# First token half used ahead of the second half's transposes; five low parts made by GpSimd; the third block's program inside the branch

## The edit

Four things change. (1) After f1, f2 and f3 TensorE no longer turns both halves and meets the others: the stage by halves turns a half right before it uses it, so the matmuls of tt = 0 stand ahead of the transposes of tt = 1; t1 does the same. (2) In mk the two halves are turned after the second and the third tile instead of both after the second, and ScalarE evicts all of mk. (3) GpSimd makes the low part of the second tile of misc, rva and sva, and of both tiles of t1. (4) The third block's program stands in both arms of the branch, behind the experts; the meeting behind the experts is gone, and VectorE's last scatter-adds are put between the steps of the normalisation.

```diff
+POOLED = [1 + min(n for n, q in enumerate(SEQ) if q[0] == name) for name in ("misc", "rva", "sva")] + [E1, E1 + 1]
...
         def split_tile(L, n):
 
+            if L.kind == "V" and n in POOLED:
+                return
...
             for tt in range(2):
+                pe_turn_half(T_, ("x", j), X if j < 7 else XN, tt, ("norm", j, tt) if j < 7 else ("xn", tt))
                 b = Y.take(T_, (name, 0, tt, 0))
                 T_.wait_ge(*turned_half(("x", j), tt))
...
+        def post(T_, name):
+
+            T_.also(name, T_.kind)
...
+        def pe_norm_parts(T_, j):
+            yield
+            for tt in range(2):
+                pe_turn_half(T_, ("x", j), X, tt, ("norm", j, tt))
+                yield
...
             with L.e.If(v == 0):
                 L.path, L.seen = "z", dict(seen)
                 few(L)
-                if L.kind in "TAV":
-                    meet(L, "out")
-                else:
-                    met(L, "out")
...
-                if i == n and L.kind == "V":
-                    for tt in range(2):
-                        dve_scatter(L, NE - 1, tt)
...
-        def dve_norm3(V):
+        def dve_norm3(V, add):
...
-            for tt in range(2):
-                for h in range(2):
-                    dve_stats(V, ACC, tt, h)
-                dve_centre(V, 7, ACC, tt)
-                if tt == 0:
-                    dve_scale(V, 7, 0)
+            add(0)
+            for h in range(2):
+                dve_stats(V, ACC, 0, h)
+            dve_centre(V, 7, ACC, 0)
+            add(1)
+            dve_scale(V, 7, 0)
+            for h in range(2):
+                dve_stats(V, ACC, 1, h)
             rms(0)
+            dve_centre(V, 7, ACC, 1)
             dve_scale(V, 7, 1)
             dve_turn_half(V, ("x", 7), XH, XL, 0)
-            split_tile(V, E1 + 1)
             rms(1)
             dve_turn_half(V, ("x", 7), XH, XL, 1)
             split_tile(V, E1 + 2)
...
+        def pe_end(T_):
+            W.from_first()
+            Y.from_first()
+            weave(tiles3(T_), pe_side3(T_))
+            for tt in range(2):
+                pe_turn_half(T_, "m3", ACC, tt, ("acc3", tt, 1))
+            run(pe_tm(T_, "o3", XP, 8, D, D, [turned_half("m3", 1)]))
...
+        def pool_end(G):
+            split_tile(G, POOLED[3])
+            split_tile(G, POOLED[4])
+            G.wait_ge("norm", 7, 1)
+            G.wait_ge("scr")
...
+        def sync_end(S):
+            for n in range(E0 + RAWS, len(SEQ)):
+                load_tile(S, n)
+            S.wait_ge("ev", ("o3", 0, 1, 1))
+            S.e.dma_start(out.rearrange("a (t p) n -> p (a t) n", p=P), X[:, :, :]).then_inc(sem_out, 16)
+            S.e.wait_ge(sem_out, 16)
...
             pe_ffn(T_, "f1", HB, [("f1u", "f1d")], 22, [turned(("x", "in"), 8)], 2)
-            pe_norm_end(T_, 0)
-            meet(T_, "f1")
+            post(T_, "f1")
             run(pe_tm_halves(T_, "misc", 288, 0))
...
-            weave(pe_fm(T_, "mk", (MH, ML), 8, D, 256, m), after(1, pe_norm_end, T_, 1))
+            weave(pe_fm(T_, "mk", (MH, ML), 8, D, 256, m), pe_norm_parts(T_, 1))
...
-            branch(T_, pe_gathered, pe_dense)
-            for tt in range(2):
-                pe_turn_half(T_, ("x", 7), XN, tt, ("xn", tt))
-            weave(tiles3(T_), pe_side3(T_))
...
+            branch(T_, lambda _: (pe_gathered(T_), pe_end(T_)), lambda _: (pe_dense(T_), pe_end(T_)))
...
-            weave(ev_fm(A, "mk", D, 256, fm_both(mK)), after(1, act_norm_end, A, 1))
+            weave(ev_fm(A, "mk", D, 256, fm_act(mK)), act_norm_parts(A, 1))
...
-            weave(ev_fm(V, "mk", D, 256, fm_both(mK)), after(1, dve_norm_end, V, 1))
+            weave(ev_fm(V, "mk", D, 256), dve_norm_parts(V, 1))
...
+            split_tile(G, POOLED[0])
...
-            branch(G, lambda _: None, lambda _: None)
...
+            branch(G, pool_end, pool_end)
```

More of the change, by code:

```diff
@@ L399, in take, with from_first @@
         return self.tiles[j]
+    def from_first(self):
+        self.i = 0
     def all_empty(self):
@@ L1000, in pe_norm_end, with act_norm_parts, dve_norm_parts @@
                 pe_turn_half(T_, ("x", j), X, tt, ("norm", j, tt))
-        def act_norm_end(A, j):
+        def pe_norm_parts(T_, j):
[3 more added lines that the diff above has]
+                yield
+        def act_norm_parts(A, j):
+            yield
             for tt in range(2):
                 act_turn_half(A, ("x", j), XH, tt)
-        def dve_norm_end(V, j):
+                yield
+        def dve_norm_parts(V, j):
             for tt in range(2):
                 dve_turn_half(V, ("x", j), XH, XL, tt)
+                yield
         def x_of(j):
@@ L2186, in branch @@
                 many(L)
[L2187 to L2190, removed]
             L.path, L.seen = None, seen
@@ L2231, in pe_dense @@
                 T_.also("odown", i - 1)
-            W.all_empty()
-            Y.all_empty()
         def ev_dense(L):
@@ L2277, in ev_dense @@
                 refill(L, t)
-            split_tile(L, E1)
+            if L.kind == "A":
+                split_tile(L, E1)
         def dve_choose(V, e):
@@ L2437, in ev_gathered @@
                         refill(L, L.tile(f"e{e}u"))
-                if i == n:
+                if i == n and L.kind == "A":
                     split_tile(L, E1)
@@ L3168, in dve_side3, with act_end, dve_end @@
                 yield
+        def pe_end(T_):
[5 more added lines that the diff above has]
+            run(pe_tm(T_, "o3", XP, 8, D, D, [turned_half("m3", 1)]))
+        def act_end(A):
+            act_norm3(A)
+            weave(tiles3(A), act_side3(A))
+            run(ev_tm(A, "o3", 8, D, D, ev_o3))
+        def dve_end(V, add):
+            dve_norm3(V, add)
+            V.splits_last = True
+            weave(tiles3(V), dve_side3(V), lambda: refill(V, None, True))
+            V.splits_last = False
+            run(ev_tm(V, "o3", 8, D, D, ev_o3))
+        def pool_end(G):
[3 more added lines that the diff above has]
+            G.wait_ge("scr")
+            for tt in range(2):
+                n = P * (tt + 1)
+                src = bass.AP(d["scr"].tensor, T - 1 - tt * P, [[384, P], [P * 385, 16], [1, n]])
+                small_load(G, f"bi{tt}", BI[:, :, tt * P:tt * P + n], src)
+            small_load(G, "cm", cm_[:, :, :, :].rearrange("p a t c -> p (a t c)"), d["c_cmpm"])
+            small_load(G, "w2", W2[:, :, :, :].rearrange("p a b n -> p (a b n)"), d["w2c"])
+        def sync_end(S):
[4 more added lines that the diff above has]
+            S.e.wait_ge(sem_out, 16)
         def tensor(T_):
@@ L3208, in tensor @@
             pe_ffn(T_, "f2", HB, [("f2u", "f2d")], 22, x_of(2), 2)
-            pe_norm_end(T_, 3)
-            meet(T_, "f2")
+            post(T_, "f2")
             run(pe_tm_halves(T_, "rva", 512, 3))
@@ L3222, in tensor @@
             pe_ffn(T_, "f3", HB, [("f3u", "f3d")], 22, x_of(4), 2, pe_bias)
-            pe_norm_end(T_, 5)
-            meet(T_, "f3")
+            post(T_, "f3")
             run(pe_tm_halves(T_, "sva", 512, 5))
@@ L3234, in tensor @@
             pe_router(T_)
-            branch(T_, pe_gathered, pe_dense)
-            for tt in range(2):
-                pe_turn_half(T_, ("x", 7), XN, tt, ("xn", tt))
-            weave(tiles3(T_), pe_side3(T_))
-            for tt in range(2):
-                pe_turn_half(T_, "m3", ACC, tt, ("acc3", tt, 1))
-            run(pe_tm(T_, "o3", XP, 8, D, D, [turned_half("m3", 1)]))
+            branch(T_, lambda _: (pe_gathered(T_), pe_end(T_)), lambda _: (pe_dense(T_), pe_end(T_)))
         def scalar(A):
@@ L3305, in scalar @@
             act_router(A)
[L3306 to L3309, removed]
+            branch(A, lambda _: (ev_gathered(A), act_end(A)), lambda _: (ev_dense(A), act_end(A)))
         def vector(V):
@@ L3381, in vector @@
             dve_router(V)
[L3382 to L3387, removed]
+            branch(V, lambda _: (ev_gathered(V), dve_end(V, lambda tt: dve_scatter(V, NE - 1, tt))),
+                   lambda _: (ev_dense(V), dve_end(V, lambda tt: None)))
         def gpsimd(G):
@@ L3402, in gpsimd @@
             pool_gb(G, 3, ("norm", 2, 1))
+            split_tile(G, POOLED[1])
             pool_gb(G, 4, ("norm", 3, 1))
@@ L3414, in gpsimd @@
             small_load(G, "scr", bass.AP(d["scr"].tensor, 0, [[P * 385, 16], [385, P], [1, 384]]), src)
+            split_tile(G, POOLED[2])
             pool_gb(G, 6, ("norm", 5, 1))
@@ L3439, in sync @@
                 *S.landed(sem_ld["x"], 16, "x"))
[L3440 to L3445, removed]
+            for n in range(E0 + RAWS):
+                load_tile(S, n)
+            branch(S, sync_end, sync_end)
         kinds = (("T", "pe", tensor), ("A", "act", scalar), ("V", "dve", vector), ("G", "pool", gpsimd),
```

## The program it belongs to

```
# first block
x = layer_norm(A * x + 0.5 * swiglu(x))            # f1
h = x @ w_in ; x = layer_norm(A * x + merged(h) @ w_out)        # misc, xbc, ..., wo
x = layer_norm(A * x + memory_xattn(x, mem) @ w_mo)             # mk, mq, mv, mo
x = layer_norm(A * x + 0.5 * swiglu(x))            # f2
# second block
x = layer_norm_2(A2 * x + retention_mixer(x))      # rva, rqk, ..., ro
x = layer_norm_2(A2 * x + swiglu(x))               # f3
x = layer_norm_2(A2 * x + stick_breaking_mixer(x)) # sva, sk, sq, ..., so
x = layer_norm_2(A2 * x + moe_swiglu(x))           # 8 experts, top 2
# third block
h = rms_norm_3(x) ; proj = h @ w_in                # t1, t2, ...
x = x + merged(proj) @ w_out                       # o3
```

## The kernel as it stood

| | |
|---|---|
| median of three runs | 2868.31 us |
| the profiled execution, its own time | 2869.92 us |
| its span | 2867.8 us |
| TensorE matmul busy | 2659.3 us (93%) |
| TensorE weight load busy | 2299.2 us (80%) |
| VectorE busy | 1962.8 us (68%) |
| ScalarE busy | 1531.4 us (53%) |
| GpSimd busy | 16.2 us (1%), 30 instructions |
| mean granted TensorE clock | 0.955 of full speed |
| HBM read | 625.77 MB, 220 GB/s over the span |

### Its profile

One profiled execution on the slowest core, in us unless ns is written; L12 is line 12 of the kernel. 1 busy time (PEld: TensorE's weight loads), 2 busy tenths in 40 slices (PEclk: granted clock), 3 DMA queues, 4 the chain that ended last, 5 costly groups with the idle time before them and its releaser, 6 DMA issues.

```text
span 2867.8 us, 34412 instructions
## 1 busy us (share of the span) xinstructions
PE 2659.3 (93%) x14799; PEld 2299.2 (80%) x14799; DVE 1962.8 (68%) x1950; ACT 1531.4 (53%) x1601; POOL 16.2 (1%) x30
## 2 busy tenths in 40 slices
PE   8987998998998998998976999999999999988998
PEld 8987986886997976997875888888888888866877
DVE  4556579655455655446446898989889898966854
ACT  4435544433443343443444777777767777755753
POOL 0000000000000000000000000000000000000000
PEclk9998998999999999999977999999999999998999
DMA  6544342453455544474404999999989999974432
GB/s 247 186 162 155 121 152 103 135 184 107 163 189 180 178 146 146 178 211 174 169 10 170 355 357 347 358 347 358 346 337 361 345 360 347 359 274 147 147 118 88
DMA packets 88638, 632.25 MB, mean 220 GB/s; under 512 B 9792, under 2 KB 9808, under 8 KB 13472
## 3 DMA queue, kind: packets, MB, share of 16 engines
q1 hardware_dynamic: 84496, 610.24, 57.5%
q0 software_dynamic: 3984, 19.76, 2.5%
HBM read 625.77 MB, written 4.19 MB: 220 GB/s over the span
## 4 chain that ended last, share of the span: by engine, by line
PE 84%; DVE 11%; ACT 3%; issue 1%; DMA 0%; DVEq 0%; SPq 0%; ACTq 0%
PE pw L707 14%; PE pw L708 14%; PE pw L709 14%; PE py L707 11%; PE py L708 11%; PE py L709 11%; DVE lo L689 3%; ACT hi L686 1%; PE pw L878 1%; PE pw L2376 1%; DVE st L913 1%; DVE X L927 1%; DVE X L920 1%; PE pw L853 1%; DVE C L1344 1%
## 5 line engine op out<-in xcount | busy, mean ns | idle before, releaser
L689 DVE TENSOR_TENSOR lo<-raw,hi 128x2048 fp32r<-128x2048 f32 x414 | 942.7, 2278 | 450.1 <-ACT hi L686 449.3
L686 ACT ACTIVATE hi<-raw 128x2048 fp32r<-128x2048 f32 x414 | 786.3, 1900 | 454.6 <-PE py L709 363.1
L707 PE MATMUL pw<-XH,hi 128*128 128x256 f32 x1688 | 485.4, 288 | 14.7 <-DVE lo L689 4.9
L708 PE MATMUL pw<-XL,hi 128*128 128x256 f32 x1688 | 483.0, 286 | 0.0
L709 PE MATMUL pw<-XH,lo 128*128 128x256 f32 x1688 | 482.9, 286 | 0.0
L689 DVE TENSOR_TENSOR lo<-raw,hix 128x2048 fp32r<-128x2048 f32 x168 | 385.0, 2293 | 53.4 <-ACT hix L686 49.5
L708 PE MATMUL pw<-lo,GH 128*128 128x512 f32 x896 | 354.2, 395 | 0.0
L707 PEld LDWEIGHTS pw<-XH,hi 128*128 128x128 f32 x1688 | 329.8, 195 | 19.7 <-DVE lo L689 6.1
L686 ACT ACTIVATE hix<-raw 128x2048 fp32r<-128x2048 f32 x168 | 321.7, 1916 | 39.1 <-PE py L709 37.5
L708 PEld LDWEIGHTS pw<-XL,hi 128*128 128x128 f32 x1688 | 329.8, 195 | 1.3
L709 PEld LDWEIGHTS pw<-XH,lo 128*128 128x128 f32 x1688 | 329.4, 195 | 0.0
(11 more groups left out here) (509 smaller groups left out, 3838.3 us busy)
## 6 DMA issues: line engine op xcount, KB each, us to landing
raw<-in_wts SPq DMA_DIRECT2D x577, 1024.0 KB, 4.8
GB<-in_rows POOLq DMA_DIRECT2D x8, 1024.0 KB, 4.9
scratch_bias<-dr POOLq DMA_DIRECT2D x1, 3072.0 KB, 35.4
BI<-scratch_bias POOLq DMA_DIRECT2D x1, 2048.0 KB, 15.4
raw<-in_wts SPq DMA_DIRECT2D x3, 512.0 KB, 3.3
raw<-in_wts SPq DMA_DIRECT2D x2, 576.0 KB, 3.3
X<-in_x SPq DMA_DIRECT2D x1, 1024.0 KB, 5.2
nrow<-in_rows POOLq DMA_DIRECT2D x2, 512.0 KB, 4.9
```

Source lines behind the costliest of these rows:

```text
L686: L.e.activation(hi, raw, ACT.Copy).then_inc(*L.up("hi", n))
L689: L.e.tensor_tensor(lo, raw, f32(hi), ALU.subtract).then_inc(*L.up("lo", n))
L707: T_.e.matmul(o, x[0], w[0], start=first, stop=False)
L708: T_.e.matmul(o, x[0], w[1], start=False, stop=False)
```

## Timing with the edit

The edit saved 0.62% of the run time.

The changed kernel took 2853.33 us (median of five runs, 2845.57 to 2855.82), beside 2870.46 us for the kernel before: 17.1 us less, a ratio of 0.9938 with a 95% interval of 0.9921 to 0.9955. In a second comparison it took 2850.02 us against 2870.66 us, ratio 0.9932 (0.9915 to 0.9948). The forecast was 2857 us. The profiled execution has a span of 2852.6 us, 15.2 us under that of before.

A forecast was written before the change was run, and what follows sets the result against it. TensorE waits for VectorE's normalisation where the change acts and is itself the limit elsewhere. Halves 5 + mk 2.3 + behind the experts 7.3 - moved jump 3 = 11.6 us, so 2857 us, range 2848 to 2864.

The forecast's parts named there:

- The halves: Ends of f1, f2, f3: first-half matmuls fill TensorE's gap before the second transposes; 2.3 us each at rva and sva, 0.5 at misc.
- A second start at a low clock: At rva and sva TensorE stands some 3.4 us after the second transposes and starts slow again, costing about 2.4 of 4.7 us.
- TensorE is the limit outside the changed places: Where the change acts TensorE idles for VectorE's normalisation, so gains reach the end; elsewhere TensorE is the limit and only shifts.
- the wait of the transposes for mK's eviction: In mk, TensorE's wait of 2.3 us for VectorE's eviction goes.
- Behind the experts: Low part ahead of the last yl (1.7 us) and 6.28 us without a releaser go, less 0.7 in t1: 7.3 us.
- The jump over the branch's other arm: Read as the 6.28 us without a releaser; moves to the program's end, on SyncE behind the output's transfer: half, minus 3.
- GpSimd's low parts: Assumed to have time to spare, starting while VectorE normalises; if late, each of four stages waits 4 us.

## Review

### Why the prediction was right, and where it was not

The forecast was a gain of 11.6 us; 17.1 were measured. The main cause is at the ends of the three feed-forward layers: with TensorE turning both halves first and meeting the other engines again, all else changed, the kernel took 2866.10 us, which is 12.8 us above the changed kernel's 2853.33 us (16.1 above its 2850.02 us in the same comparison). At rva and sva alone the two traces differ by 5 and 6 us. With mk alone put back the kernel took 2857.38 us (4.0 above), and with the third block put back behind the branch 2854.04 us (0.7 above).

Below, the lead is the start of a matmul in the kernel before less the start of the same matmul in the changed kernel, both from their traces.

- *The halves, forecast 0.5 + 2.3 + 2.3 us at misc, rva and sva.* This step was mis-sized: in place the lead grew by 5.2, 3.8 and 4.0 us. The forecast took TensorE's standing before the first half's matmuls as a matter of the order alone and put no price on the meeting that was dropped with it. With only the order put back the kernel took 2853.24 us, which can't be told from the changed kernel; with the meeting put back as well it took the 12.8 us more. The meeting had held rva's first product until VectorE had made the second half's XL (the low part of its transposed activations); without it that product begins right behind the transposes. In place this is worth 2.6, 2.9 and 3.0 us at misc, rva and sva, of which the 2.6 at misc are lost again before mk. Some 5 us more of the difference stand in mo, in the matmuls on QK and in ro, where the run with the meeting has a lower granted clock; whether the meeting is to blame for these is open. Between the runs with and without the meeting, both with the halves turned first, the span differs by 13.3 us, and TensorE's busy time for the same matmuls by 9.8 us (2664.6 and 2654.8). So most of what the meeting cost shows as slower matmuls, and the smaller part as waiting.
- *A second start at a low clock that eats half of what the order wins, forecast 2.4 us each at rva and sva.* It did not come. At rva and sva the granted clock was back at its upper level (2.4 GHz) from 917.64 and 1344.31 us on, and stayed there when the second halves began at 922.88 and 1349.94 us. At misc, from the second transposes to the second half it was 2.6 us (216.16 to 218.77), where 3.4 were forecast, with 1.57 us of it idle, and that half's matmuls took 0.30 us from their second on. VectorE and ScalarE were free when the transposes came, and these ran at the full clock (1.03 against 1.97 us). The order won 2.1 us at rva and 3.1 at sva. Yet the granted clock fell elsewhere, to a mean of 0.67 in ro, and 3.8 us of the lead went between rva and sva.
- *misc, and what follows it.* It won 5.2 us in place, but 2.7 were taken back at the next wait, for dsc in the state-space part (14.7 us for 12.0), and 1.0 more before mk. The forecast held that TensorE is the limit outside the changed places, so that a gain only shifts what follows; here that was wrong.
- *mk, forecast 2.3 us for the wait of the transposes for mK's eviction.* The trace shows 5.5 us. The forecast missed the next wait: with all four banks full of transposes the third tile's products waited another 2.14 us for XL. Undoing mk alone cost 4.0 us.
- *Behind the experts, forecast 7.3 us: 8.0 for the low part ahead of yl (the low part of the last expert's weighted output) and for 6.28 us of VectorE without a releaser, less 0.7 in t1.* The lead grew by 8.5 us, and both are gone. The stretch came back as 6.12 us when the arms ended before the third block. In both of these stretches four packets that load instructions begin some 3.4 us after VectorE's last instruction, from 2577.38 to 2577.54 us in the kernel before. The changed kernel has none there. The Trainium skill ("Runtime: NRT & Kernel Launch", Instruction fetch mechanics) says that a taken branch to code outside the prefetched pages has to wait until a DMA has fetched the target. The traces agree; what fills the first 3.4 us of the stretch they do not show.
- *The jump over the branch's other arm, moved to the program's end, forecast 3 us.* From the output's issue to the span's end the time grew from 4.4 to 7.2 us: 2.8 us, as forecast, and back at 4.4 us in the run with the third block behind the branch. Four packets that load instructions stand behind the issue in the changed kernel, and none in the kernel before. That the jump is SyncE's is inferred, as the packets do not tell for which engine they are.
- *GpSimd's low parts, priced at nothing as GpSimd has time to spare.* No wait of TensorE's is put down to them, but they were not free: they held VectorE's centring, 1.28 us alone, to 2.17 us at f2 and f3 and to 4.25 us behind the experts. With one of the five given back to VectorE the centring there took 1.28 us, and the lead across that place grew by 12.0 in place of 8.5 us. With order and meeting both as before, GpSimd's low part is all that is left of the change at the three layers' ends: there the lead grew by 0.7 us at misc and shrank by 1.2 and 2.1 us at rva and sva.

So the direction, the mk wait that was named and the moved jump held. That the total fell inside the forecast's range is in part luck, as errors of both signs met in it: undoing order and meeting cost 12.8 us where 5 were forecast, and undoing the moved third block cost 0.7 us where 7.3 - 3 = 4.3 were forecast. That the net value of the branch is only 0.7 us is not settled: two of these kernels' profiles differ by up to 6.7 us over the same instructions, 6.2 of it in TensorE's busy time. What lowers the granted clock in one and not in the other is not shown.

### What to carry to other kernels

A synchronisation that is deleted along with a reordering is a change of its own: price it from what it makes the busiest engine wait for, here an XL that its next product did not need. Work moved to an idle engine is not free if it holds off an instruction of the critical chain, here VectorE's centring by up to 3.0 us: place it where that chain has no VectorE instruction with two SBUF tensor inputs. And take each won stretch on to the next wait of the profile, since a lead can end there (the wait for dsc took 2.7 of the 5.2 us won at misc). Where two variants differ by a few microseconds, compare TensorE's busy time for the same matmuls as well: 9.8 of the 13.3 us between two profiles here were a lower granted clock.

### What the runs showed of the hardware

GpSimd's subtraction of two SBUF tensors held off a VectorE instruction with two SBUF tensor inputs until its end: three centrings (at f2, at f3 and behind the experts) ended 1.07 to 1.08 us after GpSimd did, after overlaps of 1.1 to 3.2 us. Alone a centring takes 1.28 us, so at most 0.2 us of it were done during the overlap, whatever its length. The adds that read one operand from PSUM (0.69 us) and the statistics with one input (1.42 us for two) kept their times beside it. The Trainium skill ("SBUF — State Buffer", Who interferes with whom) states this rule: a VectorE instruction with two SBUF inputs contends with a GpSimd instruction that reads SBUF, the contention is an exclusive lock, and the order of issue decides which of the two blocks. The traces agree where GpSimd came first; no run here shows the other order.

GpSimd took 4.59 us for the 128 x 2048 subtraction for which VectorE takes 2.29 us.

The granted clock after a short wait was not told by the wait's length. After the same wait of about 3.2 us for VectorE in ro it stayed at its upper level (2.4 GHz) in the kernel before and with both halves turned first, and fell to a mean of 0.67 over 9 us in both profiles of the changed kernel, where a part of the stretch was at the lower level (1.2 GHz). In two other kernels that are the same as the changed one up to there, with the third block behind the branch and with one low part less on GpSimd, the mean was 0.81. On QK, after the same wait of 2.04 us, 16 matmuls took 4.55 us in the kernel before and 2.88 us with both halves turned first.

Where the branch's end was crossed, in the kernel before and with the third block put back behind the branch, VectorE stood 6.28 and 6.12 us without a releaser. In each of these stretches four packets of the queues that load instructions begin, and with the third block inside the arms both the stretch and the packets are gone from there.
